# z and delta-gate projections in rounded triples, from a ring of 16 column pieces

## The edit

The z and delta-gate weights come as sixteen column pieces of 0.5 MB in four buffer sets (the homes in ring slots 0 and 1), piece n in set n % 4, loaded when piece n - 4 has been multiplied. ScalarE rounds each, GpSimd subtracts, and TensorE uses `part_product` with the hi and lo parts of `hn`; GpSimd's sum for `hn` is gone. Four delta-gate pieces instead of two stand ahead of the wait for the inverse, and four instead of six behind it. The recurrence state moves from the home of `hn_lo` (still read) to the home of the third down block, whose load therefore moves from the middle of the z phase to behind the wait for `o_b`. VectorE does the first substitution steps ahead of the query factors.

```diff
-        WHOLE_SLOT = (0, 1, 0, 1, 2, 3, 0, 1)
+        WHOLE_SLOT = (2, 3, 0, 1)
...
+        N_GATE_PARTS, N_PARTS = 16, 32
+        PART_SETS = [n % 4 for n in range(N_GATE_PARTS)] + [(0, 1, 4, 2, 3)[n % 5] for n in range(N_PARTS - N_GATE_PARTS)]
...
-        state = {d: hn_lo.rearrange("p k t -> p (k t)")[:, i * D:(i + 1) * D] for i, d in enumerate("fb")}
+        state_home = ARENA - BLOCK
+        state = {d: arena[:, state_home + i * D:state_home + (i + 1) * D] for i, d in enumerate("fb")}
...
             def z_part(n):
-                project_part(f"zz{n // 2}", ZB + n // 4, n // 2 % 2, n % 2, hn[:, :, META:], SEQ)
+                part_product(begin(f"zz{n // 2}", PJ) if n % 2 == 0 else fills[f"zz{n // 2}"], n, hn_x)
...
-            gd_part(0)
-            gd_part(1)
+            for n in range(4): gd_part(n)
             pe.wait_ge(sem("inverse"), 2)
             for stage in (products_32, inverses_64, products_64, inverses_128):
...
                 if stage is products_32:
-                    gd_part(2)
+                    gd_part(4)
...
             for l in (b0, b1): step_values(l)
-            gd_part(3)
+            gd_part(5)
...
             for l in (b0, b1): step_keys(l)
-            gd_part(4)
+            gd_part(6)
             for l in (f0, f1): step_keys(l)
             for l in (b0, b1): step_values(l)
             for l in (f0, f1): step_values(l)
-            gd_part(5)
             for l in (f0, b0, f1, b1): step_out(l)
...
-            gd_part(6)
             norms("no", o_sq, SEQ, ("o_sq", 1, 2))
             turn[WK] += 1
             gd_part(7)
...
# ScalarE: round_part(0) ... round_part(13) are spread between its steps ahead of the wait for the inverse
             take_gate("gd", 0)
+            round_part(14)
             for l in (b0, b1, f0, f1): late_values(l)
+            round_part(15)
             for l in (b0, b1): first_state(l)
...
# VectorE
+            dve.wait_ge(sem("cleared"), 1)
+            substitute(0, 7)
             factors("nq", SEQ, rn2_r, 1.0, "ssn", "sdn", 2)
-            dve.wait_ge(sem("cleared"), 1)
-            substitute(0, 8)
+            substitute(7, 9)
             normalize("q", 0, qT[:, 0:4], SEQ, P ** -0.5)
-            substitute(8, 11)
+            substitute(9, 11)
...
# GpSimd
-            nc.gpsimd.tensor_tensor(hn, hn_hi_r.bitcast(f32), hn_lo_r.bitcast(f32), ALU.add).then_inc(sem("hn"), 1)
+            trail_part(0)
+            trail_part(1)
+            f = fills["wf3"]
+            pool.wait_ge(full[f.b], f.n + 1)
             nc.gpsimd.memset(whole(inv), 0.0).then_inc(sem("pool_chain"), 1)
...
             pool.sem_inc(sem("cleared"), 1)
+            for n in range(2, 10): trail_part(n)
             pool.wait_ge(sem("s_f"), 2)
             nc.gpsimd.memset(whole(inv_T), 0.0).then_inc(sem("cleared"), 1)
             pool.wait_ge(sem("cleared"), 2)
+            for n in range(10, 14): trail_part(n)
+            pool.wait_ge(sem("w_lo"), 2 * N_HALVES + 14)
             pool.wait_ge(sem("inverse"), 2)
...
             pool.wait_ge(sem("blocks_p"), 5)
+            trail_part(14)
...
# loads
+            def load_part(n):
+                if n < 2:
+                    sp.wait_ge(sem("w_lo"), 2 * N_HALVES - 2 + 2 * n)
+                elif n < 4:
                     last = readers[N_HALVES - 1]
                     sp.wait_ge(full[last.b], last.n + 1)
                 else:
+                    part_done(n - 4 if n < N_GATE_PARTS + 2 else max(n - 5, N_GATE_PARTS - 1))
+                sp.dma_start(set_raw[part_set(n)], FRONT[ZB + n // 4][:, n % 4 * QUARTER:(n % 4 + 1) * QUARTER]).then_inc(part_in(n)[0], 16)
+            for n in range(N_GATE_PARTS + 2): load_part(n)
             sp.wait_ge(sem("o_b"), 4)
             sp.dma_start(w_router, A["w_router"]).then_inc(sem("router_in"), 16)
             load_gate_up(0, 0, [0])
+            load_down_first(1, 1)
+            for n in range(N_GATE_PARTS + 2, N_GATE_PARTS + 5): load_part(n)
             load_down_first(0, 0)
             load_down_second(0)
```

More of the change, by code:

```diff
@@ L177, in build @@
         FIN, K0, GF, K1, V0, V1, GF2, WF, Q0, Q1, ZB, GD, WD, WO2 = 28, 29, 30, 31, 32, 33, 34, 35, 36, 37, 38, 40, 42, 44
-        N_PARTS, PART_SETS = 16, (0, 1, 4, 2, 3)
+        N_GATE_PARTS, N_PARTS = 16, 32
+        PART_SETS = [n % 4 for n in range(N_GATE_PARTS)] + [(0, 1, 4, 2, 3)[n % 5] for n in range(N_PARTS - N_GATE_PARTS)]
         PART_IN = {0: "slot0_in", 1: "second_in", 2: "slot1_in", 3: "small_in", 4: "ws_in"}
         N_HALVES = 2 * ZB
-        PART_BEFORE = {0: whole_in(2), 1: 16 * 5, 2: whole_in(3), 3: 16 * 6, 4: 16}
+        QUARTERS_IN = 16 * (2 * N_HALVES // RAW)
+        PART_BEFORE = {0: QUARTERS_IN, 1: 16 * 5, 2: QUARTERS_IN, 3: 16 * 6, 4: 16}
         top[0] = layer_base
@@ L234, in build @@
         top[0] = layer_base
-        hn, hn_hi_r = chunked(both(KD * LEN), KD)
+        _, hn_hi_r = chunked(both(KD * LEN), KD)
         qT_and_v = place(HEADS * LEN)
@@ L246, in build @@
         y_delta_hi_r = h1_hi_r
-        hn_lo, hn_lo_r = chunked(both(KD * LEN), KD)
-        state = {d: hn_lo.rearrange("p k t -> p (k t)")[:, i * D:(i + 1) * D] for i, d in enumerate("fb")}
+        _, hn_lo_r = chunked(both(KD * LEN), KD)
+        state_home = ARENA - BLOCK
+        state = {d: arena[:, state_home + i * D:state_home + (i + 1) * D] for i, d in enumerate("fb")}
         level_mask = place(4 * META)
@@ L392, in part_set @@
         def part_set(n):
-            return PART_SETS[n % 5]
+            return PART_SETS[n]
         def part_in(n):
-            return sem(PART_IN[part_set(n)]), PART_BEFORE[part_set(n)] + 16 * (n // 5 + 1)
+            return sem(PART_IN[part_set(n)]), PART_BEFORE[part_set(n)] + 16 * PART_SETS[:n + 1].count(part_set(n))
         h_pairs = [arena[:, at:at + 2 * SEQ].rearrange("p (k t) -> p k t", k=2)
@@ L412, in build @@
         down_c = place(BLOCK)
+        assert free_from <= state_home and down_c.offset == arena[:, state_home:state_home + BLOCK].offset
         down = [[down_a, down_b], [down_c, down_b]]
@@ L416, in build @@
         ODD_CUT = KD - 2
-        gate_up_in = [whole_in(4 + j) + 16 * (0, 0, 4, 3)[j] for j in range(PER)]
+        gate_up_in = [whole_in(j) + 16 * (0, 0, PART_SETS.count(0), PART_SETS.count(2))[j] for j in range(PER)]
         two_of = lambda x: x.rearrange("p (k t) -> p k t", k=2)
@@ L850, in to_tokens @@
                     end(f, last)
[L852 to L864, removed]
             def part_weights(n):
@@ L877, in part_product @@
                                    k == 0, k == KD - 1)
-                last.then_inc(full[f.b] if n % 2 or n == 14 else sem("parts"), 1)
+                last.then_inc(full[f.b] if n % 2 or n == N_PARTS - 2 else sem("parts"), 1)
             def first_two(f, n, x_hi, x_lo, hi_at, lo_of, pairs_first):
@@ L1100, in z_part @@
             def z_part(n):
-                project_part(f"zz{n // 2}", ZB + n // 4, n // 2 % 2, n % 2, hn[:, :, META:], SEQ)
+                part_product(begin(f"zz{n // 2}", PJ) if n % 2 == 0 else fills[f"zz{n // 2}"], n, hn_x)
             def gd_part(n):
-                project_part(f"gd{n // 2}", GD + n // 4, n // 2 % 2, n % 2, hn[:, :, META:], SEQ)
+                part_product(begin(f"gd{n // 2}", PJ) if n % 2 == 0 else fills[f"gd{n // 2}"], 8 + n, hn_x)
             def wf(j):
@@ L1155, in _ @@
             meta_values()
-            pe.wait_ge(sem("hn"), 1)
             z_part(0)
@@ L1223, in _ @@
             out_spread(1)
-            first_two(begin("wd0"), 0, y_delta_hi_r, y_delta_lo_r, 17, "y_delta", 4)
+            first_two(begin("wd0"), N_GATE_PARTS, y_delta_hi_r, y_delta_lo_r, 17, "y_delta", 4)
             for j in range(1, 4):
                 f = begin(f"wd{j}")
-                part_product(f, 2 * j, (y_delta_hi_r, y_delta_lo_r))
-                part_product(f, 2 * j + 1, (y_delta_hi_r, y_delta_lo_r))
-            first_two(begin("wp0", PJ), 8, y_sum_hi_r, y_sum_lo_r, 21, "merged2", 3)
+                part_product(f, N_GATE_PARTS + 2 * j, (y_delta_hi_r, y_delta_lo_r))
+                part_product(f, N_GATE_PARTS + 2 * j + 1, (y_delta_hi_r, y_delta_lo_r))
+            first_two(begin("wp0", PJ), N_GATE_PARTS + 8, y_sum_hi_r, y_sum_lo_r, 21, "merged2", 3)
             def wp_part(n):
                 f = begin(f"wp{n // 2 + n // 7}", PJ) if n % 2 == 0 or n == 7 else fills[f"wp{n // 2}"]
-                part_product(f, 8 + n, (y_sum_hi_r, y_sum_lo_r))
+                part_product(f, N_GATE_PARTS + 8 + n, (y_sum_hi_r, y_sum_lo_r))
             wp_part(2)
@@ L1345, in first_products @@
                     for j in range(PER):
-                        pe.wait_ge(sem(f"slot{WHOLE_SLOT[4 + j]}_in"), gate_up_in[j] + 8 * m)
+                        pe.wait_ge(sem(f"slot{WHOLE_SLOT[j]}_in"), gate_up_in[j] + 8 * m)
                 if u == 1:
@@ L1736, in first_out, with round_part @@
                 act.sem_inc(sem("o_first"), 1)
+            def round_part(n):
```

(86 more changed lines are left out.)

## The program it belongs to

```python
proj = hn @ w_in                                   # 256 tokens + 16 meta tokens, D = 1024
f_in, qkv, z, ab, gate_f, gate_d = split(proj)     # z and gate_d: 1024 columns each
...
o = o_fwd + o_bwd                                  # gated delta recurrence, both directions
o = rms_norm_2(o, out_norm_g) * silu(z)
y_d = o @ w_delta
merged = sigmoid(gate_f) * y_f + sigmoid(gate_d) * y_d
return merged @ w_out                              # then the experts read 2 MB blocks of weights
```

## Where the time went without the edit

| | |
|---|---|
| median of three runs | 1171.86 us (1171.26 to 1172.09) |
| span of the profiled execution | 1167.6 us |
| TensorE matmul busy | 1019.9 us (87%) |
| VectorE busy | 506.4 us (43%) |
| GpSimd busy | 427.5 us (37%) |
| ScalarE busy | 380.4 us (33%) |
| chain that ended last | PE 57%, DMA 27%, DVE 8%, POOL 2%, ACT 2% |

### Profiler output for the unedited kernel

How to read it: one execution, slowest core, us unless ns; L and a number is a source line. 1 busy time by engine, 2 the same in 40 slices (tenths; PEclk the granted TensorE clock), 3 DMA queues, 4 the chain that set the end, 5 groups by cost and what they waited for, 6 DMA issues and landing times.

```text
span 1167.6 us, 20205 instructions
## 1 busy us (share of the span) xinstructions
PE 1019.9 (87%) x8173; PEld 802.9 (69%) x8173; DVE 506.4 (43%) x980; ACT 380.4 (33%) x572; POOL 427.5 (37%) x192
## 2 busy tenths in 40 slices
PE   8999999999999999999999899966767667666685
PEld 6999999999999999797989797423323232332231
DVE  4346965601136887767854543222222222222213
ACT  5554354444447656334343344100000000000002
POOL 6767868888876866143031281000000000000000
PEclk9999999999999999999999899988888888888898
DMA  7644546566656544215220889999999999999995
GB/s 248 219 129 146 178 129 187 175 192 186 183 178 196 165 146 137 59 37 217 93 80 12 326 293 383 388 425 428 429 427 428 429 427 429 428 428 429 428 420 202
DMA packets 43569, 304.75 MB, mean 261 GB/s; under 512 B 5092, under 2 KB 5476, under 8 KB 30952
## 3 DMA queue, kind: packets, MB, share of 16 engines
q1 hardware_dynamic: 43208, 303.21, 69.1%
q10 hardware_dynamic: 288, 0.52, 0.1%
HBM read 302.67 MB, written 1.05 MB: 260 GB/s over the span
## 4 chain that ended last, share of the span: by engine, by line
PE 57%; DMA 27%; DVE 8%; POOL 2%; issue 2%; ACT 2%; SPq 2%; DVEq 0%; ACTq 0%; POOLq 0%
DMA arena<-gate_up 24%; PE bank L484 11%; PE bank L485 11%; PE bank L486 10%; PE bank L1357 6%; PE bank L862 5%; PE bank L1378 3%; POOL rounded L2966 1%; DMA weights<-front 1%; DMA arena<-down 1%; PE bank L826 1%; DVE arena L2091 1%; POOL rounded L2925 1%; SPq L3010 1%; PE bank L1097 1%
## 5 line engine op out<-in xcount | busy, mean ns | idle before, releaser
L2925 POOL TENSOR_TENSOR rounded<-weights,rounded 128x1024 fp32r<-128x1024 f32 x152 | 370.4, 2463 | 156.3 <-ACT rounded L1443 146.9
L484 PE MATMUL bank<-rounded 128*128 128x256 f32 (+2 forms) x776 | 219.2, 282 | 2.2 <-POOL rounded L2925 2.2
L485 PE MATMUL bank<-rounded 128*128 128x256 f32 (+2 forms) x776 | 216.5, 279 | 0.0
L486 PE MATMUL bank<-rounded 128*128 128x256 f32 (+2 forms) x776 | 216.2, 279 | 0.0
L1443 ACT ACTIVATE rounded<-weights 128x1024 fp32r<-128x1024 f32 x146 | 147.4, 1052 | 80.6 <-PE bank L486 47.6
L484 PE MATMUL bank<-rounded,rounded 128*128 128x256 f32 (+3 forms) x552 | 158.3, 287 | 2.1 <-DVEq L2346 0.8
L485 PE MATMUL bank<-rounded,rounded 128*128 128x256 f32 (+3 forms) x552 | 156.2, 283 | 0.0
L486 PE MATMUL bank<-rounded,rounded 128*128 128x256 f32 (+3 forms) x552 | 156.1, 283 | 0.0
L484 PEld LDWEIGHTS bank<-rounded 128*128 128x128 f32 (+1 forms) x776 | 145.6, 188 | 4.3 <-POOL rounded L2925 2.9
L485 PEld LDWEIGHTS bank<-rounded 128*128 128x128 f32 (+1 forms) x776 | 145.5, 187 | 0.7 <-issue 0.6
L486 PEld LDWEIGHTS bank<-rounded 128*128 128x128 f32 (+1 forms) x776 | 145.2, 187 | 0.0
(11 more groups left out here) (465 smaller groups left out, 1456.6 us busy)
## 6 DMA issues: line engine op xcount, KB each, us to landing
weights<-front SPq DMA_DIRECT2D x165, 512.0 KB, 4.2
arena<-down SPq DMA_DIRECT2D x31, 2048.0 KB, 22.0
weights<-gate_up SPq DMA_DIRECT2D x28, 2048.0 KB, 34.7
arena<-gate_up SPq DMA_DIRECT2D x28, 2048.0 KB, 33.4
weights<-front SPq DMA_DIRECT2D x4, 2048.0 KB, 8.0
weights<-gate_up SPq DMA_DIRECT2D x8, 768.0 KB, 12.5
arena<-gate_up SPq DMA_DIRECT2D x4, 1536.0 KB, 33.7
weights<-gate_up SPq DMA_DIRECT2D x4, 512.0 KB, 7.3
```

The costliest lines, as they stand in the source:

```text
L484: nc.tensor.matmul(out, a[0], b[1], start=start, stop=False)
L485: nc.tensor.matmul(out, a[0], b[0], start=False, stop=False)
L486: return nc.tensor.matmul(out, a[1], b[0], start=False, stop=stop)
L2925: nc.gpsimd.tensor_tensor(lo, raw[q % RAW], hi.bitcast(f32), ALU.subtract).then_inc(sem("w_lo"), 1)
```

## Expected

TensorE's instruction order bounds it up to the recurrence, DMA from 684 us. Next loads issue about 5.8 us earlier; the down block leaves about 3.5 us, passed to the end: 1168.4 us, range 1162.5 to 1173.0.

## On the chip

Slower: a run takes 1.4% more time than it did.

The changed kernel takes 1187.82 us (median of 4 runs, 1183.40 to 1189.97), the one before 1171.56 us on the same chip. The ratio is 1.0138, with a 95% interval of 1.0120 to 1.0157: 16.3 us slower, where 3.5 us faster had been forecast (1168.4 against the 1171.86 us measured before).

What follows compares the result with a forecast made beforehand.

Steps and rivals of the forecast that it cites:

- The step that failed: Ahead of the inverse: twelve pieces take TensorE 34.2 us where ten took 34.6, so nothing is won.
- the 9.8 us of TensorE's time that were to be saved: z and delta-gate pieces: sixteen, each 0.6 us shorter on TensorE, 9.8 us in all, not all on the path.
- The strongest counter-case: z and delta-gate pieces: ring of four sets holds up TensorE, delays inverse and scaled queries; 1175 us; chance of slower 0.17.
- the scaled queries: Behind the inverse: piece 14's rounding and subtraction go first, products ready about 614.1, asked for at 613.1; costs 1.0 us.
- the down block: Ahead of the next pieces' loads: its 2 MB cut a 5.8 us earlier issue to about 3.5 us at landing.
- The rest of the sum: Behind the inverse: four pieces for six, 11.4 against 20.8 us; with fillers lost and down block, about 3.5 us left.

## Review

### Why the prediction was wrong

**The main cause.** The change put fourteen subtractions of 2.4 us on GpSimd, thirteen of them into the stretch in which VectorE prepares and solves the triangular systems. Eleven of the thirteen held up a VectorE operation that reads two tensors from SBUF; the other two ran beside operations with an input in PSUM and cost nothing. A product of 87 columns took 2.35 us beside a subtraction, the operation of the same size behind it 0.25 us. The eleven operations, between 538 and 600 us, lost 21.3 us together, against the same operations in the kernel with fills (below). The inverse came at 604.25 instead of 587.48 us, and TensorE, which had under 2 us to spare there, waited. Ten such subtractions added to the kernel before, with no other work added and nobody reading their result, made it 1188.06 us. That this is so near the changed kernel's 1187.82 us is chance, as the changed kernel has other gains and losses; the loss of 16.7 us is not. The changed kernel with its first fourteen subtractions replaced by fills of the same time, which write and don't read, took 1173.36 us. So 14.5 of the 16.3 us lost are this by the medians, 13.1 by the ratios to the kernel before (1.0138 and 1.0026).

The Trainium skill says so: "SBUF — State Buffer", section "Who interferes with whom", has VectorE's second input come through a read port that it shares with GpSimd, so an operation with two SBUF inputs contends with a GpSimd instruction that reads SBUF and not with one that only writes, and the second to issue stands still until the first ends. By that rule the traces agree on each point: a VectorE subtraction of 156 columns took 2.48 us beside a GpSimd subtraction that had begun 0.1 us earlier, 0.32 us beside a fill, and an operation with one input in PSUM took 0.42 us beside a subtraction, as it did before the change.

**The step that failed** is "Ahead of the inverse twelve pieces stand for ten (34.2 for 34.6 us), and nothing is won." It counted TensorE alone and took the inverse as a fixed time. The inverse came 16.8 us later. TensorE was itself held up on the way by other late results of VectorE (3.6 us at one product, 1.2 us at another), reached the inverse at 597.8 instead of 589.4 us, and waited 6.5 us more; with fills it got there at 588.9 us and didn't wait. The profile before had VectorE busy for 21.65 of the 30 us from 540 to 570 us, and 22.03 of the next 30, with under 2 us between the inverse (587.48) and TensorE's arrival (589.4). A chain of small VectorE steps with so little slack should have been priced against every new GpSimd operation.

**What the waits cost besides.** TensorE's granted clock was 0.50 (1.2 of 2.4 GHz) from 604.4 to 608 us, behind the wait of 6.5 us, and 1.00 again from 610 us on; before the change it was 1.00 there. In the kernel before with the ten subtractions the same matmuls kept TensorE busy for 1024.3 instead of 1019.9 us. Of the 9.8 us of TensorE's time that were to be saved, the changed kernel shows 0.9 (1019.0 us) and the one with fills 8.8 (1011.1 us).

**The strongest counter-case named the wrong mechanism.** It was the ring of four buffer sets, whose loads, roundings and subtractions come in order and were to hold up TensorE and delay the inverse, at 1175 us. It had the inverse late, but by way of the ring. With the fills the ring, its loads and its roundings remained, and TensorE was busy for 29.96 us of the 30 from 540 us on. The ring did not hold it up there.

**A term that was mis-sized: the scaled queries.** The rounding and subtraction of piece 14 ahead of them were to cost 1.0 us: ScalarE free at about 603 us, the products done at 614.1, TensorE asking at 613.1. TensorE waited 3.7 us. With fills ScalarE began the rounding only at 604.85 us, behind the gate's activation, the products were done at 615.86, and TensorE asked at 612.2. The 7.4 us of products, idle for want of a rounding on ScalarE, could have been done long before. With the subtraction moved behind them, and fills in place of the first fourteen, the kernel took 1167.78 instead of 1173.36 us: 5.6 us, where the term was 1.0.

**A second one: the down block.** That its 2 MB ahead of the next pieces delay the first of them was right, but this was to cost 2.3 us (5.8 us earlier at the issue, 3.5 at the landing) and the first piece took 8.94 instead of 3.88 us, 5.1 more. Issued behind the three pieces, on top of the fills, the block gained nothing: 1175.42 against 1173.36 us, as the fourth piece then landed after 10.09 instead of 6.41 us.

**What was right, and what was luck.** The rest of the sum, TensorE's shorter work behind the inverse less the down block's share, was put at 4.5 us (3.5 and the 1.0 of the queries). With the contention and the queries' delay both taken away the kernel is 3.5 us faster than before (1167.78 against 1171.32 us). Its next loads are issued at 646.15 instead of 652.16 us, 6.0 us earlier, where the same terms give 6.8 (5.8 and the 1.0 of the queries): that step held. But the first piece takes 8.53 us there and lands only 1.4 us sooner than before, so the landing doesn't account for the 3.5 us at the end; where the other 2 us or so come from stays open, and that the size is near the forecast is in part luck. This is for fills in place of the low parts; how the same work would be done without them wasn't tried. Against the changed kernel the three differences are -3.5, +5.6 and +14.5 us; that they make up the loss of 16.3 is no evidence, as each is the distance from one kernel to the next.

### What to carry to other kernels

Before giving GpSimd more tensor operations, look at what VectorE does at that time. Each VectorE operation with two SBUF inputs can lose the rest of a GpSimd operation that reads SBUF, however small it is itself: here 2.1 us for one of 0.25. A chain of short operations pays once per GpSimd operation, about its whole length, and where the next stage awaits its result within 2 us nearly all of it reaches the end: 16.7 us of 19.2 with ten subtractions. On an engine that works in order, put first what already has its inputs (the queries), and not what waits for a third engine.

### What the runs showed of the hardware that was not expected

- VectorE got one operation in between two GpSimd subtractions that follow one another: beside three in a row (7.57 us from 553.62 us, in the kernel before with ten subtractions added) its steps took 2.44, 2.48 and 2.46 us. So ten subtractions cost 19.2 us, and not more, though the substitution has 62 such operations.
- Fills are not free for every VectorE operation: the three copies of 32x512 from SBUF to SBUF took 2.78 us beside them, against 1.92 us in the kernel before. What that cost at the end was not isolated.
- GpSimd was hardly slowed by VectorE: its subtractions kept 2.35 to 2.51 us in the changed kernel.
- Waits of 6.5 us and more were followed by TensorE's lower clock: 0.50 granted (1.2 of 2.4 GHz) from 604.4 to 608 us, and 0.50 again from 678 to 684 us, behind the wait of 8.6 us for the first piece of w_delta.
